# Values, state and sample values from one split of the value weights in an eight-core decoder layer

**Profile.** One profiled execution on the slowest core, in us unless ns is written; L12 is line 12 of the kernel. 1 busy time (PEld: TensorE's weight loads), 2 busy tenths in 40 slices (PEclk: granted clock), 3 DMA queues, 4 the chain that ended last, 5 costly groups with the idle time before them and its releaser, 6 DMA issues.

```text
span 395.2 us, 6416 instructions; the slowest of 8 cores (391.3 to 395.2 us)
## 1 busy us (share of the span) xinstructions
PE 373.0 (94%) x2629; PEld 352.4 (89%) x2629; DVE 241.7 (61%) x399; ACT 201.9 (51%) x267; POOL 90.9 (23%) x59
## 2 busy tenths in 40 slices
PE   0999999999999999999999999999988999999993
PEld 0788999999999999999999999988866688899992
DVE  5769686667767849495769495782664480154313
ACT  3695672289662399642696912888262332210041
POOL 0000123200721003612005500465623410000021
PEclk9999999999999999999999999999998999999997
DMA  7991346125345134363163193810287549599601
GB/s 185 326 321 78 108 123 210 57 63 162 106 78 203 55 73 105 103 156 124 56 162 104 29 250 107 277 63 27 71 217 184 201 129 325 149 316 334 248 2 56
DMA packets 21246, 58.70 MB, mean 149 GB/s; under 512 B 2432, under 2 KB 7424, under 8 KB 21216
## 3 DMA queue, kind: packets, MB, share of 16 engines
q1 hardware_dynamic: 21216, 58.28, 49.1%
HBM read 56.63 MB, written 1.64 MB: 147 GB/s over the span
## 4 chain that ended last, share of the span: by engine, by line
PE 70%; ACT 14%; issue 5%; DVE 4%; DMA 4%; POOL 2%; SPq 0%; DVEq 0%; ACTq 0%
PE ps L544 25%; PE ps L512 13%; PE ps L514 12%; PE ps L513 12%; PE ps L799 4%; DMA xraw<-in_x_prefix 3%; DVE ti L1406 2%; POOL rowhl L476 2%; ACT L1010 1%; PE ps L596 1%; DMA rowraw<-in_x_rows 1%; ACT whi L887 1%; ACT L984 1%; ACT xcs L974 1%; DVE ti L1398 1%
## 5 line engine op out<-in xcount | busy, mean ns | idle before, releaser
L512 PE MATMUL ps<-xa,whi 128*128 128x344 f32 x288 | 93.2, 324 | 0.8 <-DVE wlo L1256 0.8
L514 PE MATMUL ps<-xa,wlo 128*128 128x344 f32 x288 | 91.9, 319 | 0.0
L513 PE MATMUL ps<-xa,whi 128*128 128x344 f32 x288 | 91.9, 319 | 0.0
L544 PE MATMUL ps<-xn,raw 128*128 128x136 f32 x640 | 77.3, 279 | 0.6 <-ACT pads L1054 0.6
L544 PEld LDWEIGHTS ps<-xn,raw 128*128 128x128 f32 x640 | 76.2, 190 | 1.0 <-ACT pads L1054 0.9
L512 PEld LDWEIGHTS ps<-xa,whi 128*128 128x128 f32 x288 | 54.1, 188 | 1.7 <-DVE wlo L1256 1.2
L513 PEld LDWEIGHTS ps<-xa,whi 128*128 128x128 f32 x288 | 54.1, 188 | 0.2 <-issue 0.2
L514 PEld LDWEIGHTS ps<-xa,wlo 128*128 128x128 f32 x288 | 54.1, 188 | 0.0
L452 POOL TENSOR_TENSOR wlo<-raw,whi 128x1024 fp32r<-128x1024 f32 x10 | 26.5, 2654 | 114.7 <-ACT whi L887 114.7
L1370 DVE SCALAR_TENSOR_TENSOR xc<-xbuf,vec,xc 128x1024 f32<-128x1024 f32 (+1 forms) x48 | 35.8, 814 | 0.0
L512 PE MATMUL ps<-xa,rowhl 128*128 128x512 f32 x56 | 24.0, 429 | 4.2 <-POOL rowhl L476 3.6
(11 more groups left out here) (245 smaller groups left out, 682.4 us busy)
## 6 DMA issues: line engine op xcount, KB each, us to landing
raw<-in_w_tiles SPq DMA_DIRECT2D x72, 512.0 KB, 7.5
lraw<-in_w_tiles SPq DMA_DIRECT2D x16, 512.0 KB, 7.8
xraw<-in_x_prefix SPq DMA_DIRECT2D x4, 896.0 KB, 14.3
rowraw<-in_x_rows SPq DMA_DIRECT2D x14, 256.0 KB, 4.4
graw<-in_w_gates SPq DMA_DIRECT2D x8, 128.0 KB, 2.5
xraw<-in_x_own SPq DMA_DIRECT2D x1, 544.0 KB, 6.4
xf<-in_x_own SPq DMA_DIRECT2D x1, 544.0 KB, 6.4
out_y<-xf SPq DMA_DIRECT2D x2, 272.0 KB, 2.7
```

The costliest lines, as they stand in the source:

```text
L512: pe.matmul(dst, wh, mh, start=first, stop=False)
L513: pe.matmul(dst, wh, ml, start=False, stop=False)
L514: return pe.matmul(dst, wl, mh, start=False, stop=last)
L544: ins = pe.matmul(ps[:, bank, c0:c0 + OWN], w[:, k, :], operand[:, k, :], start=k == 0, stop=k == KT - 1)
```

**Starting point.**

- median of 3 executions: 397.39 us (396.96 to 411.92)
- the profiled execution, its own time: 397.03 us
- its span, slowest core (core 2): 395.2 us
- spans of the eight cores: 391.3 to 395.2 us
- granted TensorE clock, by core: 0.989 to 0.996
- busy: TensorE, VectorE, ScalarE, GpSimd: 94%, 61%, 51%, 23%

**Computes.**

```python
qf, kf = q.reshape(B, T, H, 128) * 128**-0.5, k.reshape(B, T, H, 128)
vf = v.reshape(B, T, H, 256)              # v = xn @ w_in[:, V], 1024 columns
# per chunk of 64 tokens, b = cumulative log decay
o = att @ vc + (qc * exp(b)) @ S
S_new = exp(b_last) * S + (kc * exp(b_last - b)).T @ vc
```

**Change tried.** The eight value tiles, their turning and the second load of the value weights go. The weights come once, in units of 128 input channels x all 1024 value columns (`w_values`). ScalarE writes a unit's high part (`values_hi`), GpSimd (two units) or VectorE (six) its low part (`values_lo`); from them TensorE makes, unit by unit after M, the own values with tokens on partitions (`own_values`, three fp32r products per 512 columns), the state (`state`, three fp32r products per head of 256 columns) and the values of the samples in plain f32 (four products of 8 stationary columns, each into its own 32 partitions). For that M is stored in a high part (ScalarE, all eight blocks) and a low part (VectorE), and xn likewise. The merge gate tiles ga6 and gb6 move behind x7, ga7 and gb7 between the first items of M; six of the seven high parts of the keys move from ScalarE to VectorE; the row buffers go from two to four and the late weight slots from sixteen to thirteen; level 0 and 1 of the attention move behind M, `ya` 0 to 2 behind the state.

```diff
-    JOBS += [f"K{_h}", ..., f"ga{_a}", f"gb{_a}", f"z{_b}", f"x{_b}", f"zg{_b}", f"ga{_b}", f"gb{_b}"]
+    else:   # last head
+        JOBS += [f"z{_b}", f"x{_b}", f"zg{_b}", f"ga{_a}", f"gb{_a}", f"ga{_b}", f"gb{_b}"]
-LATE = 16
+LATE = 13
-ROWS, ROW_HL = 2, 3
+ROWS, ROW_HL = 4, 3
...
+                src = t["w_values"][m - N_V] if N_V <= m < N_YA else t["w_tiles"][source_of(m)]
...
@@ tensor
-            v_tile(0)
-            v_tile(1)
-            m_item(0)
             pe.wait_ge(s["kT_out"], HEADS)
             gate(KT - 1, 1, A)
-            v_tile(2)
-            v_tile(3)
-            m_item(1)
+            ga_tile(KT - 1)
+            m_item(0)
             pe.wait_ge(s["i_tanh"], KT)
             gate(KT - 1, 0, A)
-            v_tile(4)
...
+            m_item(1)
+            gb_tile(KT - 1)
+            for j in range(2, 2 * PT):
                 m_item(j)
...
+            def own_values(k):
+                pe.wait_ge(s["v_lo"], k + 1)
...
+                for g in range(2):
+                    cols = slice(512 * g, 512 * (g + 1))
+                    product(ps[:, 4 + g, :], xnh[:, k, :], xnl(k), vh[:, cols], vl[:, cols], k == 0, k == KT - 1)
+            def state(k):
+                pe.wait_ge(s["m_lo"], max(6, k + 1))
+                for h in range(HEADS):
+                    product(ps[:, h // 2, h % 2 * DV:(h % 2 + 1) * DV], m_hi(k)[:, keys], m_lo(k)[:, keys], vh[:, cols], vl[:, cols], ...)
...
+                for h in range(HEADS):
+                    ins = pe.matmul(ps[QUAD * h:QUAD * h + SLEN, 2, 0:DV], xn[:, k, CHUNK:OWN], unit_raw(k)[:, DV * h:DV * (h + 1)], ...)
-            def state(h):
...
-                for k in range(KT):
-                    ins = pe.matmul(ps[:, m_bank(h), 0:DV], mf(k)[:, h * DK:(h + 1) * DK], both[:, :, k, :], start=k == 0, stop=k == KT - 1)
-            ya(0)
-            ya(1)
-            level(LV - 1)
...
+            own_values(0)
+            level(0)
+            own_values(1)
+            level(1)
+            state(0)
+            state(1)
+            for k in range(2, KT):
+                own_values(k)
+                state(k)
+                if k == 3:
+                    level(2)
+                if k == 4:
+                    level(3)
...
+            for i in range(3):
+                ya(i)
@@ scalar
+            def values_hi(k):
+                act.wait_ge(*landed(N_V + k))
+                act.wait_ge(s["job_done"], job(SPLITS[10 + k]) + 1 if k < HL else N_V + k - HL + 1)
+                act.activation(unit_split(k)[0], unit_raw(k), ACT.Copy).then_inc(s["v_hi"], 1)
...
+            r_tanh(KT - 2)
+            keys_turned(HEADS - 1)
+            gates_hi(KT - 1)
+            conv_hi(KT - 1)
+            keys_hi(0)
+            rows_hi(0)
+            merge_gates(KT - 2)
+            rows_hi(1)
...
@@ gpsimd
+            keys_lo(0)
+            gates_lo(KT - 1)
+            rows_lo(0)
+            keys_lo(1)
+            rows_lo(1)
```

More of the change, by code:

```diff
@@ L68 @@
     _a, _b = 2 * _h, 2 * _h + 1
-    LOADS += [f"x{_a}", f"z{_a}", f"zg{_a}", f"x{_b}", f"ga{_a}", f"gb{_a}", f"z{_b}", f"zg{_b}"]
-    LOADS += ([f"K{_h + 1}"] if _h < HEADS - 1 else []) + [f"ga{_b}", f"gb{_b}"]
+    LOADS += [f"x{_a}", f"z{_a}", f"zg{_a}", f"x{_b}"]
+    if _h < HEADS - 1:
+        LOADS += [f"ga{_a}", f"gb{_a}", f"z{_b}", f"zg{_b}", f"K{_h + 1}", f"ga{_b}", f"gb{_b}"]
+    else:
+        LOADS += [f"z{_b}", f"zg{_b}", f"ga{_a}", f"gb{_a}", f"ga{_b}", f"gb{_b}"]
 assert sorted(LOADS) == sorted(JOBS)
 N_V = len(JOBS)
-AFTER_V = [("ya", 0), ("ya", 1)] + [("s", j) for j in range(VT)] + [("ya", i) for i in range(2, KT)]
-N_YB = N_V + VT + len(AFTER_V)
+N_YA = N_V + KT
+N_YB = N_YA + KT
 N_WO = N_YB + KT
@@ L81 @@
 HL = 2
-LATE = 16
-LATE_SLOTS = (4, 5, 6, 7, 0, 1, 2, 3) + tuple(range(8, LATE))
+LATE = 13
+LATE_SLOTS = tuple((N_V + i) % RAW for i in range(RAW)) + tuple(range(RAW, LATE))
 T_H, T_C, T_HS, T_CS, NTAIL = 0, 1, 1 + HIST, 2 + HIST, 2 + 2 * HIST
-ROWS, ROW_HL = 2, 3
+ROWS, ROW_HL = 4, 3
 XW = HIST + SEQ + HIST + SLEN
@@ L146, in build @@
         wlo = at("wlo", [P, HL, KT, P], F32R, 7 * 4096)
[L147 to L150, removed]
+        rstd = take("rstd", [P, TOK], F32)
+        vvs = at("vvs", [P, DV], F32, 9 * 4096)
+        ktTs = at("ktTs", [P, DK], F32, 9 * 4096 + 1024)
+        pads = at("pads", [P, 512], F32, 9 * 4096 + 1536)
         atts = pads[:, 2 * P:3 * P].rearrange("p (h n) -> p h n", n=QUAD)
         ktbs = pads[:, 3 * P:4 * P].rearrange("p (h n) -> p h n", n=QUAD)
-        rstd = take("rstd", [P, TOK], F32)
         vec = take("vec", [P, KT, NV], F32)
@@ L156, in build @@
         tiny = take("tiny", [P, 5, KT], F32)
-        eps = take("eps", [P, 1], F32)
-        one = take("one", [P, 1], F32)
+        small = take("small", [P, 8], F32)
+        onrm, eps, one = small[:, 0:HEADS + 1], small[:, 5:6], small[:, 6:7]
         ones = take("ones", [P, P], F32)
@@ L168, in build @@
         gta, gtb = own[:, :, 2, :], own[:, :, 3, :]
+        xnh = at("xnh", [P, KT, CHUNK], F32R, top[0])
         th = take("th", [P, 2, 2, OWN], F32)
+        wa2 = take("wa2", [6 * RANK, HEADS * DK], F32R)
+        assert KT * CHUNK * 4 <= 2176 + 2048
         xn = take("xn", [P, KT, OWN], F32)
@@ L188, in kth, with m_hi, m_lo, xnl @@
             return xa[:, 2 * tt + part, 0:512]
[L190 to L196, removed]
+        def m_hi(c):
+            return xa[:, 8 + c, 512:1024]
+        def m_lo(c):
+            return xa[:, 4 + c, 512:1024] if c < KT // 2 else xa[:, c, 0:512]
+        def xnl(k):
+            return xa[:, 2 + k // 4, 512 + k % 4 * P:512 + (k % 4 + 1) * P]
+        vv = xf[:, 0:2, 512:1024]
+        def ktT(h):
+            return xf[:, 2 + h // 2, OWN + h % 2 * P:OWN + (h % 2 + 1) * P]
+        yam = xf[:, 0:KT, 0:OWN]
         st = xf[:, 8:8 + HEADS, 0:DV]
@@ L347, in m_bank, with gate_bank, unit_split, unit_raw @@
         def m_bank(c):
-            return 4 + (c + 1) % 4
-        def m_stored(c):
-            return s["m_act" if c % 2 == 0 else "m_dve"], c // 2 + 1
+            return 4 + (c + 1) % 4 if c < KT // 2 else c - KT // 2
+        def gate_bank(i):
+            return 3 if i == KT - 1 else 7
+        def unit_split(k):
+            return whi[:, k % HL].rearrange("p a b -> p (a b)"), wlo[:, k % HL].rearrange("p a b -> p (a b)")
+        def unit_raw(k):
+            return tile_at(N_V + k).rearrange("p a b -> p (a b)")
+        def y_bank(i):
+            return (6, 7, 0, 1)[i % 4]
         M_ITEMS = [(half, tt) for half in range(2) for tt in range(PT)]
@@ L382, in load_rows @@
                 half, tt = M_ITEMS[j]
-                if j < ROWS:
+                if j < 2:
                     sp.wait_ge(s["bown_ok"], HEADS)
+                elif j < ROWS:
+                    sp.wait_ge(s["kT_done"], HEADS)
+                    sp.wait_ge(s["w_ok"], KT - 2)
                 else:
@@ L412, in _ @@
             load_rows(1)
-            for m in range(N_V, N_V + VT):
-                load(m)
             for j in range(2, len(M_ITEMS)):
                 load_rows(j)
-                if j == PT:
+                if 3 <= j <= 6:
+                    load(N_V + j - 3)
+                if j == 7:
+                    load(N_V + 4)
+                if j == 10:
                     sp.wait_ge(s["kt_lo"], PT)
                     sp.dma_start(masks[:, :], t["level_masks"]).then_inc(s["mask_in"], 16)
-                if j >= PT:
-                    load(N_V + VT + j - PT)
-            load(N_V + VT + PT)
+            for m in range(N_V + 5, N_YA):
+                load(m)
             sp.wait_ge(s["m_done"], 2)
             sp.dma_start(st0[:, :, :], t["state_gla"]).then_inc(s["st0_in"], 16)
-            for m in range(N_V + VT + PT + 1, N_YB):
+            for m in range(N_YA, N_YB):
                 load(m)
@@ L484, in _, with values_lo @@
                     split(f"K{h + 1}")
[L485 to L488, removed]
+                    gates_lo(2 * h + 1)
+            keys_lo(0)
+            gates_lo(KT - 1)
+            rows_lo(0)
             keys_lo(1)
-            for j in range(1, len(M_ITEMS)):
+            rows_lo(1)
+            for j in range(2, PT):
+                keys_lo(j)
                 rows_lo(j)
-                if j < PT - 1:
-                    keys_lo(j + 1)
+            def values_lo(k):
+                pool.wait_ge(s["v_hi"], k + 1)
+                hi, lo = unit_split(k)
+                pool.tensor_tensor(lo, unit_raw(k), hi.bitcast(F32), ALU.subtract).then_inc(s["v_lo"], 1)
+            rows_lo(PT)
+            pool.wait_ge(s["xn_hi"], 1)
+            pool.wait_ge(s["job_done"], LAST_X + 1)
+            pool.tensor_tensor(xa[:, 2:4, 512:1024].rearrange("p a (b n) -> p a b n", b=4), xn[:, :, 0:CHUNK].rearrange("p (a b) n -> p a b n", a=2),
+                               xnh[:, :, :].rearrange("p (a b) n -> p a b n", a=2).bitcast(F32), ALU.subtract).then_inc(s["xn_lo"], 1)
+            rows_lo(PT + 1)
```

(180 more changed lines are left out.)

183 lines of the change are left out of this document (75 added, 108 removed).

**Forecast.** TensorE was taken as the bound from 242.3 to 340.4 us. 397.4 less 2.5 of work, 3 of row waits, 2 to 3 of small waits and slow clock, plus 4 of new wait, gives 393.0 us, range 387.5 to 398.5.

**After the run.** The kernel now needs 0.96% more time.

The changed kernel is slower: the ratio of its time to that of the kernel before is 1.0096, 95% interval 1.0069 to 1.0123. The profiled execution took 400.9 us (397.0 before), its span is 399.1 us on core 0 (395.2 on core 2 before).

A forecast was written before the change was run, and what follows sets the result against it.

The forecast's parts named there:

- TensorE's work falls by 1.6 to 3.5 us: From the last x tile's end to the first state product: 30.1 us of TensorE work removed, 26.6 to 28.5 added.
- Four row buffers and fewer loads remove most of the 3.6 us of row waits: TensorE's waits for the rows of M: four buffers and fewer weight loads remove most of 3.6 us, 3 in the sum.
- A new wait of 3 to 5 us: During the last x tile's convolution, 11 to 14 us, TensorE has about 9 us of work; 4 us added.
- Small waits and slow clock give back 2 to 3 us: Small waits of TensorE and the slow clock around them: 2 to 3 us taken off in the sum.
- ScalarE and VectorE about keep up in the value stage: In the value stage TensorE takes about 3.3 us a unit; ScalarE and VectorE should about keep up.
- The slower way that was named: ScalarE's and VectorE's chain lags, TensorE stalls 1.5 us in each of eight value units: 405 us; slower by over 2% 0.05.

**Why the prediction was wrong.**

The forecast was 393.0 us, a gain of 1.1%; the kernel became 1.0% slower.

The main cause is one place in ScalarE's order. The high part of the last row operand of M stands behind an exponential of the attention that waits for VectorE's recurrences, stores and level operands. TensorE waits 3.7 us for it and then runs eight matmuls 0.43 instead of 0.23 us apart. With that one copy moved ahead of the exponential, and nothing else changed, the kernel takes 395.4 and 395.7 us where the changed kernel on the same chip takes 400.6, and the kernel before 396.4 to 397.7.

Step by step:

- *TensorE's work falls by 1.6 to 3.5 us (2.5 in the sum).* Right in kind, and just under the low end: eight value tiles, the f32 state and ten transposes (30.1 us) gave way to units of 3.57 us, 28.6 us in all: 1.5 us. Own values and state took 11.9 us each where 11.1 were counted, the samples 4.7 for 4.4. The samples' four products do stand side by side: 0.59 us where eight records one after the other, at the 0.22 us that one of 256 columns took in the old state, would be about 1.76 (an estimate).
- *Four row buffers and fewer loads remove most of the 3.6 us of row waits (3 in the sum).* This is the step that failed. The waits for rows became 5.6 us: 3.7 for the last row operand, and 1.0 and 0.9 us behind GpSimd's other low parts. The prediction took a wait for GpSimd's low part to be a matter of loads and buffers, and did not follow ScalarE's order to what stands ahead of each high part. In the new order that is item 12, then the level 0 exponential, then item 13, with TensorE having only item 12 (2.8 us) between them.
- *A new wait of 3 to 5 us, with some slow clock behind it, where the value tiles had covered the last convolution (4 in the sum).* Right in place and cause; the wait itself was shorter, 2.2 us, and with about 1.6 us of slow clock behind it (16 records of 136 columns took 2.86 us instead of 1.85, some five gate matmuls 0.1 us more each) it comes to 3.8. It came from the place named, the gate weights' low part behind that of the keys on GpSimd. With it put first, in company with the mended row order, the time fell from 398.9 to 396.1 us on one chip, 2.8 us.
- *Small waits and slow clock give back 2 to 3 us.* Wrong in its size, and the prediction gave no reason for it. The kernel before lost about 1.6 us to its slow stretch (the twelve matmuls of that item took 4.61 us), but the 3.7 us wait brought one as long (4.62 us), so nothing was gained there; small waits fell from 1.3 to 0.7 us.
- *ScalarE and VectorE about keep up in the value stage.* Right there: 0.3 us of waiting. The slower way that was named, stalls in every unit, did not happen. VectorE was late ahead of that stage, amid the last items of M.

With the measured terms the sum comes near: work −1.5, row waits +2.0, gate wait with its slow clock +3.8, small waits −0.6, slow clock at the rows −1.6 +1.6, together +3.7 us, against 3.9 between the undisturbed runs (400.9 and 400.86 against 397.0). The terms forecast were −2.5, −3, +4 and, for small waits and slow clock together, −2 to −3. So of some 8 us between the two sums, 5.0 are the row waits.

That the old waits for rows were not mainly loads could be read in the kernel before. The chain behind two of the four (start, us on it, what):

```profile
294.19 1.17 ACT lev L1143
295.36 0.53 ACT rowhl L1040
295.95 1.60 POOL rowhl L476
297.60 0.50 PE ps L512
...
309.01 4.68 DMA rowraw<-in_x_rows
313.71 0.64 ACT rowhl L1040
314.42 1.59 POOL rowhl L476
316.06 0.50 PE ps L512
```

The longest, 2.1 of the 3.6 us, ended at 297.60 behind the same level 0 exponential, which stood ahead of a row's high part in the old order too. By their chains the waits that ended at 275.5 us (0.6) and 309.0 us (0.3) also stood behind other work of ScalarE. Only the one that ended at 316.06, 0.5 us, stood behind a load; in the changed kernel no high part waits for a load in this stretch.

Why VectorE was so late has two parts. Its last two recurrences begin at 268.5 us, where the first of them began at 258.9 before, as ScalarE now makes both roots together behind more row copies; that this costs time was only read from the traces, no run undid it. And it shares with GpSimd, which is now busy without a break from 274.4 to 288.7 us. With GpSimd's low parts of six row items and two value units cut to 8 of their columns, VectorE's product fell from 3.30 to 1.22 us and its last scan from 4.46 to 2.31, it reached the level operands 5.9 us sooner, counted from its first recurrence product, the waits for rows were gone, and the kernel took 398.0 us, about as good as the mended order (398.9 on that chip). The same sharing stretched the low part of the last row operand from 1.3 to 4.0 us, some 2.7 of the 3.7 us that TensorE waited. So the wait goes when the copy moves ahead of the exponential, and it goes when GpSimd's load is lifted; the first costs nothing.

What the row order alone gives on the other chip (6.5 us with the gate order mended) differs from the 5.0 us of the comparison above. Of these 1.5 us, 1.1 stand right behind the wait: there the first 14 matmuls after it took 6.05 us (300.33 to 306.38) instead of the changed kernel's 4.92 (302.38 to 307.30), as the slow clock lasted longer. Whether the chip or the earlier start did that stays open.

**What to carry to other kernels.**

When an engine's order is rebuilt, go through it once for each operand that the bottleneck engine needs next, and ask what stands ahead of it and what that waits for; an engine that is half idle can still hold the bottleneck for another engine's chain. Before a wait of the old kernel is booked as a gain, follow its chain back to what really ended it. Work moved from the bottleneck to VectorE and GpSimd together has to be priced at their lengths in company, not alone. A gain of 1 to 3 us of busy time is smaller than one wait with the slow clock behind it, so look for the new waits before adding up the work.

**What the runs showed of the hardware.**

VectorE's and GpSimd's elementwise instructions stretched each other as whole blocks. A 1,032-column product, 1.22 us alone, began at 277.40 us beside a GpSimd instruction that ended at 279.60 and itself ended at 280.70, 1.10 us after it; the scan, 2.31 us alone, began at 283.17 beside one that ended at 285.46 and ended at 287.63, 2.17 us after it. The next GpSimd instruction, 1.3 us alone, took 3.27 us, until 1.06 us after the scan's end. In each case the one that came second ended about its own length after its partner had. The low part of the last row operand shows it for a whole row of instructions: it is recorded from 298.31 to 302.33 us, 1.13 us past the last of VectorE's level instructions in between (301.20), as if it had got no turn among them. The Trainium skill, "SBUF — State Buffer", section "SBUF: two separate sides", calls the pair of memory ports that VectorE and GpSimd share "an exclusive lock, not a bandwidth split", which one of them holds for a whole instruction, when VectorE's has two inputs in SBUF and GpSimd's reads SBUF; the trace agrees with it in these cases.

TensorE also lost clock without a wait ahead. In the kernel with both orders mended, on the slowest core, matmuls of 512 columns stood 0.26 us apart from 264 to 273 us, between the 0.23 and the 0.43 seen elsewhere. The granted clock was 0.81 from 264 to 272 us there (core 7) and 0.82 on core 6; on cores 0, 2 and 4 it was 1.00 in the same stretch of the same run.

The chips differ by more than the change is worth: the kernel before took 396.4 to 397.7 us on one and 402.4 to 405.6 in most runs on another, and the kernel with the row order mended 395.4 to 395.7 and 398.8 to 400.0.
